# The bias of the mixing product as a matrix product over all 128 rows of the array

**Profiler page.** How to read it: one execution, slowest core, us unless ns; L and a number is a source line. 1 busy time by engine, 2 the same in 40 slices (tenths; PEclk the granted TensorE clock), 3 DMA queues, 4 the chain that set the end, 5 groups by cost and what they waited for, 6 DMA issues and landing times.

```text
span 629.0 us, 9762 instructions; the slowest of 8 cores (620.3 to 629.0 us)
## 1 busy us (share of the span) xinstructions
PE 549.0 (87%) x2780; PEld 226.0 (36%) x2780; DVE 427.7 (68%) x583; ACT 379.8 (60%) x592; POOL 72.8 (12%) x71
## 2 busy tenths in 40 slices
PE   0136969989999999999899998899999999999995
PEld 0032424434444445444233333333333333333332
DVE  2231476195557466455577999997979889797976
ACT  3114676675484584564555766667776777677653
POOL 1333400350050050240000000000000000000000
PEclk9999979789999999999799999999999999999998
DMA  8999964050111100007770233021212112020243
GB/s 221 328 284 308 314 173 135 1 155 5 19 68 67 19 0 1 2 1 133 150 220 0 82 108 144 36 102 34 108 60 68 67 55 81 1 102 33 69 152 149
DMA packets 20050, 63.76 MB, mean 101 GB/s; under 512 B 4512, under 2 KB 5408, under 8 KB 17952
## 3 DMA queue, kind: packets, MB, share of 16 engines
q1 hardware_dynamic: 15264, 57.11, 27.2%
q0 software_dynamic: 4736, 6.03, 6.4%
HBM read 58.29 MB, written 10.88 MB: 110 GB/s over the span
## 4 chain that ended last, share of the span: by engine, by line
PE 61%; DVE 10%; DMA 10%; issue 7%; ACT 5%; SPq 4%; POOL 2%; DVEq 0%; ACTq 0%; POOLq 0%
PE p_O L645 10%; PE p_A L432 9%; PE p_A L621 8%; PE p_M L696 8%; PE p_A L625 6%; DMA s_QrR<-xs 4%; PE p_O L432 4%; DVE s_accD L1281 4%; DMA s_QrU<-w_in_u 4%; PE p_A L441 2%; POOL s_sga L1402 2%; SPq L1471 2%; PE p_M L669 2%; PE p_O L441 1%; ACT s_PT L928 1%
## 5 line engine op out<-in xcount | busy, mean ns | idle before, releaser
L928 ACT ACTIVATE s_PT<-p_A 128x1024 bf16<-128x1024 f32 x160 | 163.6, 1023 | 88.7 <-PE p_A L625 63.2
L1281 DVE TENSOR_TENSOR s_accD<-s_accD,s_PT 128x1024 f32<-128x1024 f32 x152 | 185.7, 1222 | 19.5 <-ACT s_PT L928 10.0
L645 PE MATMUL p_O<-s_PT,s_ckv_tok 128*128 128x512 bf16 x320 | 96.2, 382 | 6.8 <-ACT s_PT L928 4.5
L621 PE MATMUL p_A<-s_QpT,s_ckvT 128*128 128x512 bf16 x320 | 96.1, 382 | 1.4 <-DVE s_aout L1241 1.2
L625 PE MATMUL p_A<-s_QrR,s_KrT 64*128 64x512 bf16 x256 | 50.6, 392 | 0.0
L1083 DVE TENSOR_REDUCE s_ss<-s_sga 128x4 f32<-128x512 f32 x20 | 13.6, 684 | 51.9 <-POOL s_sga L1402 51.9
L621 PEld LDWEIGHTS p_A<-s_QpT,s_ckvT 128*128 128x128 bf16 x320 | 31.0, 98 | 40.8 <-issue 4.5
L645 PEld LDWEIGHTS p_O<-s_PT,s_ckv_tok 128*128 128x128 bf16 x320 | 25.0, 97 | 48.6 <-issue 32.6
L454 PE MATMUL p_A<-s_sc_b,s_hT 128*128 128x2 bf16 x128 | 4.5, 165 | 36.9 <-POOL s_hT L1389 21.8
L1402 POOL TENSOR_TENSOR s_sga<-s_vt 128x512 f32<-128x512 f32 x20 | 22.1, 1104 | 112.2 <-ACT s_vt L821 112.2
L625 PEld LDWEIGHTS p_A<-s_QrR,s_KrT 64*128 64x128 bf16 x256 | 12.3, 93 | 55.2 <-issue 55.2
(11 more groups left out here) (275 smaller groups left out, 854.1 us busy)
## 6 DMA issues: line engine op xcount, KB each, us to landing
s_xres<-xs SPq DMA_DIRECT2D x15, 512.0 KB, 4.0
ys<-s_yres SPq DMA_DIRECT2D x12, 512.0 KB, 2.9
s_xin<-xs SPq DMA_DIRECT2D x8, 512.0 KB, 5.0
s_wo_st<-w_o SPq DMA_DIRECT2D x8, 512.0 KB, 3.9
s_xin<-xp SPq DMA_DIRECT2D x4, 512.0 KB, 9.5
s_QpT<-w_ada SPq DMA_DIRECT2D x2, 1024.0 KB, 12.0
s_aout<-w_ada SPq DMA_DIRECT2D x2, 1024.0 KB, 17.2
s_sgb<-w_ada SPq DMA_DIRECT2D x2, 1024.0 KB, 22.1
```

The costliest lines, as they stand in the source:

```text
L621: pe.matmul(ps[:, hh * 512:(hh + 1) * 512], lhsT=ckvT[:, k0:k0 + 128], rhs=QpT[:, q0:q0 + 512], start=True, stop=False)
L645: ins = pe.matmul(psO[:, hh * 512:(hh + 1) * 512], lhsT=ckv_tok[:, c * 128:(c + 1) * 128], rhs=PT[U % 4][:, hh * 512:(hh + 1) * 512], star ...
L928: act.activation(out=PT[U % 4][:, :], in_=psA[U % 2][:, :], func=AF.Exp).then_inc(a_exp, 1)
L1281: dve.tensor_tensor(out=ad[:, :], in0=ad[:, :], in1=PT[U % 4][:, :], op=ALU.add).then_inc(v_acc, 1)
```

**Starting point.**

| what | value |
|---|---|
| median of 3 runs (all three) | 673.38 us (691.61, 673.38, 630.81) |
| the profiled execution's own time | 630.64 us |
| span of its slowest core, core 5 | 629.0 us (the eight: 620.3 to 629.0) |
| TensorE matmul busy | 549.0 us, 87% of the span |
| VectorE, ScalarE, GpSimd busy | 427.7, 379.8, 72.8 us |
| chain that ended last | PE 61%, DVE 10%, DMA 10%, issue 7%, ACT 5% |
| mean granted TensorE clock, core 5 | 0.977 |

**Computes.**

```python
def _chunk_mlp(u, v, w_s, b_s, g_v):
    ...
    u = jax.nn.gelu(u)
    v = _rmsnorm(jax.nn.gelu(v).reshape(B, L, A_HEADS, A_HEAD_DIM), g_v)
    v = v.reshape(B, n, CHUNK, A_HEADS, A_HEAD_DIM)
    mixed = jnp.einsum('hpq,bnqhd->bnphd', w_s, v) + b_s.T[:, :, None]
    return u * mixed.reshape(B, L, A_WIDTH)
```

**Change tried.**

`ones_b` and `b_s` get 128 partitions in place of one. All of `ones_b` is set to one. All of `b_s` is set to zero by VectorE at the start, and the DMA that casts the bias writes row 0 alone; GpSimd, which issues that DMA, waits for the zeros by a new semaphore. The bias matmul then contracts over 128 rows, 127 of which add zero. Both matmuls around it have 128 rows, as before.

```diff
-        b_s = sb("b_s", [1, 512], BF16, sa)
-        ones_b = sb("ones_b", [1, 128], BF16, sa)
+        b_s = sb("b_s", [128, 512], BF16, sa)
+        ones_b = sb("ones_b", [128, 128], BF16, sa)
...
+        v_bs = sem("v_bs")
...
-                    pe.matmul(bank, lhsT=ones_b[0:1, :], rhs=b_s[0:1, :], start=True, stop=False)
+                    pe.matmul(bank, lhsT=ones_b[:, :], rhs=b_s[:, :], start=True, stop=False)
...
-            dve.memset(ones_b[:], 1.0)
+            dve.memset(ones_b[:, :], 1.0)
+            dve.memset(b_s[:, :], 0.0).then_inc(v_bs, 1)
...
-            pool.dma_start(out=b_s[:], in_=b_s_d).then_inc(d_ws, 16)
+            pool.wait_ge(v_bs, 1)
+            pool.dma_start(out=b_s[0:1, :], in_=b_s_d).then_inc(d_ws, 16)
```

**Forecast.** TensorE was taken as the limit where the change acts. A saving of 1 to 2 us would take the profiled 629.0 us to some 627.5 us and the median to 672.0 us; range 628 to 688 us.

**Effect.** About level: a run takes 0.31% less time than it did.

Over 21 executions each, the changed kernel took 627.66 us in the median (lowest 625.08) and the kernel before 630.59 us (lowest 627.41). The ratio is 0.9969, 95% interval 0.9957 to 0.9981: faster by 0.31%, about 2.0 us. The two medians lie 2.9 us apart, a little more than the interval's 1.2 to 2.7 us. Some executions of either kernel take tens of microseconds longer (one of the changed kernel took 679.95 us, with four cores at a mean clock of 0.86 to 0.90); the ratio leaves them out, and two of the three times known before the forecast, 691.61 and 673.38 us, are of that length, so their median stood some 43 us above what the kernel normally takes.

A forecast was written before the change was run, and what follows sets the result against it.

The forecast's parts named there:

- where the time would come from: Around the bias matmul: it takes 0.32 us against 0.216 for equal columns; overlapping the next weight load saves about 0.10 us.
- one of the two changes in a mix: At the mixing matmuls' first weight load behind the bias: 0.10 us for each of 20 mix steps, 2.1 us if all on path.
- a like loss at the bias's own load: At the weight load of the bias itself: a possible further loss that could add as much, up to another 2.1 us.
- the 1 to 2 us that were counted: Whole kernel: saving expected to reach the end, with only two of a group's four mixes in the chain.
- half of it hides: Each group's mixes: only two of four stand in the chain; VectorE and the transposes' evictions cover the others.
- the base: Whole kernel: starting time for the forecast median of 672.0 us; the three times before lay between 630.81 and 691.61 us.
- its small term: Whole kernel: the bias saving, counted as 1 to 2 us, a fall of 0.2%.
- nothing else moved the time: Zeroing at the start and the bias matmul: zeroing adds nothing on the path; the matmul gets no longer, columns set its time.
- The slower way: Behind each of five groups: 127 more active rows bring low-clock stretches, some 20 us added, 693 us; slower by over 2%: 0.03.

**Why the mechanism was right, and the forecast time wrong.**

**The main cause.** The kernel became 2.0 us (0.31%) faster because the bias matmul has the same 128 rows as the matmuls ahead of it and behind it. In these runs TensorE lost 0.10 us at each change between 128 rows and one or 64: in the kernel before, the first weight load behind the bias started 0.31 us after the bias's matmul, and with equal rows it started together with it. A mix step had two such changes. Its bias went from 0.32 to 0.21 us and its four mixing matmuls from 0.33 to 0.22. With only the row count put back to one, and all else of the change kept, the ratio to the kernel before was 1.0010 (0.9998 to 1.0023); with 64 rows it was 0.9999. With the bias cut in four, the one-row form took 0.16 us for each matmul of 128 columns and the 128-row form 0.055. In groups 1 to 3 the stretch from the last projection to the next group's took 5.51 to 5.55 us on every one of the eight cores in place of 5.92 to 5.97, at a granted clock of 1.00 in both kernels.

**Right: where the time would come from.** The prediction read the loss from a bias of 512 columns that stood in the chain of waits with 0.32 us beside projection matmuls of 0.216 us with as many columns, and from a weight load that came 0.32 us behind the last with 0.23 us of idle time. Both were gone in the changed kernel (0.21 us; 0.22 us behind, no idle time). The Trainium skill, page "TensorEngine Tiling (Array Packing)", section "Key Properties", says that changing the tiling mode drains TensorE. The trace shows a loss of that kind, 0.10 us a change; that a matmul over 1 or 64 rows counts as another tiling mode, no run here shows. The Trainium skill, page "TensorE: Matmul & The Clock Gate", section "The mechanism", says that a weight load is pulled ahead of running matmuls when it targets row groups that don't conflict, or the background weight buffer, and in its list of what overlaps that it does so only when the row groups differ. The list does not fit the runs here: the load behind the 128-row bias, with the same 128 rows, started with the running matmul, and the loads around a bias of 1 or 64 rows lost 0.10 us each. The measurement decides.

**Wrong in size: one of the two changes in a mix.** The sum took 0.10 us for each mix and named "a like loss at the bias's own load" only as a possibility. The measured price is 0.21 us a mix, both sides of the bias. Two mixes of four on the path make that 0.42 us a group; the chains of the two kernels differ by 0.42, 0.42, 0.42, 0.41 and 0.35 us in the five groups, 2.02 us, against the 1 to 2 us that were counted and the 1.5 us that the forecast took.

**Right for three groups, by luck for two: half of it hides.** Of the 4.2 us that TensorE saves, half arrives. The forecast read one group and counted two of four mixes on the path. In the second, third and fourth group that is so: behind the second mix the chain passes to the eviction of the transposes (1.46 us on ScalarE), and the last two mixes run beside it. In the first group all four mixes stand in the chain, and half of their 0.84 us is lost again ahead of the first scores, where the chain waits 0.41 us in place of 0.09 and the last transposes take 0.54 us in place of 0.45; in the last the chain before ran by VectorE's products behind the first mix. That these two also gain 0.42 and 0.35 us was not foreseen.

**Wrong: the base, and with it the range.** This is the step that failed. The forecast took the median of the three known times, 673.38 us, as what the kernel before takes, subtracted its small term, gave 672.0 us, and let the spread of those three alone set the range, 628 to 688 us. Over 21 executions the kernel before took 630.59 us in the median, 43 us under that base, and 627.41 us at its lowest. So the lowest of the three, 630.81 us, was no floor but its usual time, and a low end 2.8 us under it left less than the saving and the kernel's own scatter together. The measured 627.66 us lies 0.3 us under that end, of a range 60 us wide for an effect of 2 us. The better base was at hand: the trace that the sum was read from belongs to an execution of 630.64 us, which agrees with 630.81. Less 1 to 2 us it gives 628.6 to 629.6 us, and with the measured 2.0 us 628.6. The last 1 us to the measured median is the difference between the medians, 2.9 us, and the ratio, 2.0 us; its cause is open.

**Right: nothing else moved the time.** Setting the 128 x 512 tile to zero took VectorE 0.485 us, 1.5 us after the start, and the DMA of the bias was issued at 40.3 us and its values used at 97.7. With these parts kept and one row put back the ratio to the kernel before was 1.0010 (0.9998 to 1.0023), so they cost nothing measurable. The bias matmul's own record is no longer than before: 379 ns with 128 rows, 385 with one.

**The slower way did not come.** It was feared that 127 more active rows would bring stretches at a low granted clock behind each of the five groups. Between 140 and 290 us, which holds the second to the fourth group, all eight cores stayed at 1.00, as before. Behind the first group (103 to 119 us) all eight cores of the changed kernel's trace had a low stretch, against two in the kernel before and five with one row put back; behind the last (294 to 312 us) four had one, against eight in both of these. These are single executions. On the slowest core the clock cost no more than before (mean 0.978, and 0.977 before). Nor does it explain the gain, which stands in stretches at 1.00 in both kernels.

**What to carry to other kernels.**

A matmul over one or 64 rows between neighbours of 128 rows cost TensorE two waits here that its own duration does not show: compare the spacing of consecutive matmuls with that of others of as many columns (0.32 against 0.216 us), and look for weight loads with "issue" idle time ahead of them. Padding the short operand with zeros to 128 rows removed them at no cost in matmul time (379 against 385 ns); what arrives at the end is only the share that stands in the chain, and that is to be read for each group. Take the base of a forecast from the execution whose trace is read, not from a median that lies far above it.

**What the runs showed of the hardware that was not expected.**

The price of a change of the row count was 0.10 us whether the smaller side has 1 or 64 rows, and it was the same behind a matmul of 512 columns (0.32 against 0.216 us) as behind one of 128 (0.16 against 0.055 us).

Alternating one-row and 128-row matmuls was followed by a lower clock: the mean granted clock of the slowest core was 0.964 with the bias cut in four one-row pieces, and 0.978 with the same pieces of 128 rows. On that core the level dropped from 1.00 to 0.50 in the fourth mix of the second group, some 5 us after the alternation began, and did not drop around the third group's. Over all eight cores, between 140 and 290 us, every core of the one-row cut had a stretch at the lower level and none of the 128-row cut had one. PE was listed as busy without a pause (5.00 us of 5.00) ahead of the drop, so the busy column alone does not warn of it.

The attention stage's 64-row score matmuls show the same idle time of 0.42 us with the releaser "issue" ahead of each pair of their weight loads (54.9 us over 256 loads in the changed kernel). What that costs the kernel was not tried.
